# Retiming a software-pipelined decoder trunk: later key scores, sparser gate products, evenly spread queries, sums one row later

**Profile.** One profiled execution on the slowest core, in us unless ns is written; L12 is line 12 of the kernel. 1 busy time (PEld: TensorE's weight loads), 2 busy tenths in 40 slices (PEclk: granted clock), 3 DMA queues, 4 the chain that ended last, 5 costly groups with the idle time before them and its releaser, 6 DMA issues.

```text
span 1951.5 us, 19707 instructions
## 1 busy us (share of the span) xinstructions
PE 1620.0 (83%) x5142; PEld 780.7 (40%) x5142; DVE 1350.1 (69%) x3704; ACT 384.7 (20%) x1192; POOL 1146.7 (59%) x1085
## 2 busy tenths in 40 slices
PE   7998689989887868879888678898997787777777
PEld 3544634444444423434435243344443442222222
DVE  1431487868777777867876777786887788677763
ACT  2321111222121121222211112132211112111111
POOL 2000375545666776645675776655665777777773
PEclk9998899889998979989998799999998899999999
DMA  9666799999999999999999999999999999999996
GB/s 323 255 215 231 284 413 411 401 371 366 413 411 402 399 407 413 411 402 385 391 412 410 407 398 411 411 403 411 365 412 413 410 391 398 409 409 409 409 409 258
DMA packets 216040, 744.44 MB, mean 381 GB/s; under 512 B 21896, under 2 KB 38884, under 8 KB 215928
## 3 DMA queue, kind: packets, MB, share of 16 engines
q0 software_dynamic: 147984, 537.42, 69.5%
q1 hardware_dynamic: 67944, 205.75, 27.5%
HBM read 742.04 MB, written 1.05 MB: 381 GB/s over the span
## 4 chain that ended last, share of the span: by engine, by line
PE 38%; DMA 30%; DVE 13%; issue 10%; POOL 6%; ACT 1%; SPq 0%; POOLq 0%; DVEq 0%; ACTq 0%
DMA rows<-in_peer_v_dram,gidx 20%; PE acc L833 14%; PE pmm L556 13%; POOL rows L1149 6%; DMA wring<-in_nsa_w_v_dram 5%; DVE rows L1537 5%; PE pmm L811 4%; PE pmm L592 2%; DMA rows<-in_peer_u_dram,gidx 2%; DMA wring<-in_w_in_dram 2%; DVE x L1563 1%; PE psc L616 1%; PE paux L544 1%; PE ppo L640 1%; DMA wring<-in_peer_w_q_dram 1%
## 5 line engine op out<-in xcount | busy, mean ns | idle before, releaser
L833 PE MATMUL acc<-rows,diag 128*128 128x512 f32 x1568 | 818.8, 650 | 225.8 <-DMA rows<-in_peer_v_dram,gidx 193.2
L1149 POOL DMA_INDIRECT rows<-in_peer_u_dram,gidx x512 | 565.2, 1104 | 407.2 <-issue 148.4
L1149 POOL DMA_INDIRECT rows<-in_peer_v_dram,gidx x512 | 561.9, 1097 | 178.3 <-issue 140.3
L833 PEld LDWEIGHTS acc<-rows,diag 128*128 128x128 f32 x1568 | 293.3, 202 | 656.7 <-DMA rows<-in_peer_v_dram,gidx 349.0
L556 PE MATMUL pmm<-wring,hT 128*128 128x512 f32 x1024 | 498.2, 607 | 8.8 <-DMA wring<-in_w_in_dram 5.4
L1537 DVE CUSTOM_DVE_ANT_0 rows<-rows,hn 128x1024 f32<-128x1024 f32 x388 | 472.5, 1223 | 9.7 <-DMA rows<-in_peer_u_dram,gidx 1.5
L556 PEld LDWEIGHTS pmm<-wring,hT 128*128 128x128 f32 x1024 | 189.3, 196 | 201.6 <-issue 187.9
L1104 ACT ACTIVATE diag<-ident,wv 128x128 f32<-128x128 f32 x392 | 149.0, 393 | 368.8 <-DVE wv L1556 276.7
L1563 DVE SCALAR_TENSOR_TENSOR x<-rows,wv,x 128x1024 f32<-128x1024 f32 x120 | 154.3, 1286 | 36.4 <-DMA rows<-in_peer_v_dram,gidx 36.2
L1537 DVE CUSTOM_DVE_ANT_0 rows<-rows,pmm 128x1024 f32<-128x1024 f32 x124 | 150.1, 1219 | 36.9 <-DMA rows<-in_peer_u_dram,gidx 35.2
L811 PE MATMUL pmm<-hT,wring 128*128 128x128 f32 x1024 | 129.2, 286 | 13.0 <-DMA wring<-in_peer_w_q_dram 12.3
(11 more groups left out here) (247 smaller groups left out, 1223.0 us busy)
## 6 DMA issues: line engine op xcount, KB each, us to landing
wring<-in_w_in_dram SPq DMA_DIRECT2D x96, 1024.0 KB, 9.6
wring<-in_peer_w_q_dram SPq DMA_DIRECT2D x32, 1024.0 KB, 10.0
wring<-in_w_in_dram SPq DMA_DIRECT2D x16, 1040.0 KB, 9.3
wring<-in_w_out_dram SPq DMA_DIRECT2D x16, 1024.0 KB, 9.2
wring<-in_nsa_w_k_dram SPq DMA_DIRECT2D x8, 1024.0 KB, 31.2
wring<-in_nsa_w_v_dram SPq DMA_DIRECT2D x8, 1024.0 KB, 36.3
rows<-in_peer_u_dram,gidx POOLq DMA_INDIRECT x512, 11.8
rows<-in_peer_v_dram,gidx POOLq DMA_INDIRECT x512, 12.1
```

Source lines behind the costliest of these rows:

```text
L833: last = mmul(acc[:, half, :], diag[:, m % NDIAG, :], rows[:, k, 512 * half:512 * half + 512], start=first, stop=True, skip_group_check=True)
L1149: nc.gpsimd.indirect_dma_start(out=rows[:, k, :], out_offset=None, in_=table.rearrange("l e d -> (l e) d"), in_offset=bass.IndirectOffsetO ...
```

**Old kernel.**

| what | value |
|---|---|
| time, median of 3 runs | 1956.94 us (1954.2 to 1958.48) |
| the profiled execution: time, span | 1953.31 us, 1951.5 us |
| TensorE busy | 1620.0 us (83%) |
| VectorE busy | 1350.1 us (69%) |
| GpSimd busy | 1146.7 us (59%) |
| ScalarE busy | 384.7 us (20%) |
| moved by DMA | 744.44 MB, mean 381 GB/s |
| of it gathers / weights queue | 537.42 MB / 205.75 MB |
| mean granted TensorE clock | 0.937 |

**Task.**

```python
for l in range(DEPTH):                       # 2
    h = rms_norm(x, norm1_g[l])
    proj = h @ w_in[l]                       # 1024 x 7184
    ...                                      # o_fox, o_lru, o_dil, o_nsa
    gates = jax.nn.sigmoid(mg).reshape(B, S, N_BRANCHES, D)
    merged = (gates[:, :, 0] * (o_fox @ w_br_fox[l]) + gates[:, :, 1] * (o_lru @ w_br_lru[l])
              + gates[:, :, 2] * (o_dil @ w_br_dil[l]) + gates[:, :, 3] * (o_nsa @ w_br_nsa[l]))
    x = x + merged @ w_out[l]
    h2 = rms_norm(x, norm2_g[l])
    x = x + peer_ffn(h2, peer_w_q[l], peer_sub_keys[l], peer_u[l], peer_v[l])

# peer_ffn, per block of 128 positions
q = (xb @ w_q).reshape(PEER_BLOCK, PEER_HEADS, 2, PEER_D_KEY // 2)
s = jnp.einsum('thpd,pnd->thpn', q, sub_keys)
v_half, i_half = lax.top_k(s, k)             # k = 16, then the best 16 of 16 x 16 pairs
...
act = jax.nn.gelu(jnp.einsum('td,thkd->thk', xb, u[expert]))
return jnp.einsum('thk,thkd->td', g * act, v[expert])
```

**Change tried.** Six things move. Key scores of a unit come at tick 24 of a unit instead of 16, and the softmax of the selection at 14 instead of 5. Gate products are laid out 2 per 3 ticks instead of 3 per 4. After head 0, the queries of the other seven heads go out at 9 per 4 ticks in one run, where they went at 4 per tick in two bursts. Sums run 16 ticks behind the dots instead of 14. U rows are gathered 8 rows ahead instead of 9. Of the last 12 rows of all, every third (four rows) is summed on VectorE, where all of the last step's rows were summed on TensorE.

```diff
-LEAD = 9
-SUM_AT = 14
+LEAD = 8
+SUM_AT = 16
...
-KEYS_AT = 16
+KEYS_AT = 24
...
 def by_vector(n):
-    return n // (TOPK * PH) < STEPS - 1 and n % TOPK in DVE_ROWS
+    if n // (TOPK * PH) < STEPS - 1:
+        return n % TOPK in DVE_ROWS
+    return n >= TOPK * UNITS - 12 and n % 3 == 0
...
     for i in range(4):
-        gate.append(spread(16, t, 3, 4))
+        gate.append(spread(16, t, 2, 3))
...
-    q = spread(64, out["x"] + 8, 4, 1) + spread(64, 242, 4, 1)
+    q = spread(16, out["x"] + 8, 4, 1)
+    q += spread(112, q[-1] + 1, 9, 4)
...
-assert TK["q"][3][15] < 242 and TK["q"][7][15] < TICKS + TK["gain1"] - EARLY
+assert TK["q"][7][15] < TICKS + TK["hT0"] - 1 - EARLY
...
-                    if -1 <= g < UNITS - 1 and j == 5:
+                    if -1 <= g < UNITS - 1 and j == 14:
                         softmax_exp(g + 1)
```

**Outcome.** New time over old: 1.0035, so close to no change.

| | before | after |
|---|---|---|
| time, median of 15 runs each | 1956.32 us (1952.03 to 1958.48) | 1961.69 us (1958.43 to 1965.44) |
| ratio | | 1.0035, 95% interval 1.0026 to 1.0045: 5 to 9 us slower |
| the profiled execution: time, span | 1953.31, 1951.5 us | 1965.43, 1963.6 us |
| rate of the DMA, 0 to 260 us | 271 GB/s | 248 GB/s |
| TensorE waiting for V rows in the ring | 193.2 us | 144.0 us |

The profiled execution of after lies at the upper end of its runs, 12 us above that of before, more than the 5 to 9 us of the ratio, so differences between the two traces show where time goes and the ratio says how much.

The account below looks back on a forecast made before the run. The memory system was taken to bound the kernel. 1957 - 6 (the middle) + 8 (the opening) - 3 (the end) = 1956 us, set to 1954 us for possible further relief; range 1941 to 1965 us.

Parts of the forecast that it names:

- the step boundaries: Where steps meet: even queries and later sums only shift waits inside a saturated stretch, so no time was charged.
- the opening: Start of the run: unit 1's key scores after head 6 delay VectorE's first dot to about 241; 8 us lost.
- The middle: Overlapped blocks at 370 GB/s where gate products, attention and sums meet: thinner gate products win 6 us over all three.
- The end: Last ten rows: VectorE takes about three in parallel, then the landing of rows limits; 3 us gained instead of 5.
- the block start and the later queries: Might relieve more of the overlapped blocks, which put the likeliest case at 1954 us instead of the summed 1956.

**Why the prediction missed.**

The prediction gave 1954 us and leaned to faster; the ratio is 1.0035 (1.0026 to 1.0045), a median of 1961.69 us against 1956.32. The main cause is the even layout of the queries, the products that compute the next step's queries for its eight heads. Put alone into the kernel before, it made it 13 us slower (ratio 1.0067, 1.0039 to 1.0094); put back into two bursts in the changed kernel, it made that 11 us faster. It costs in two places.

**At the step boundaries, which the prediction had at nothing.** It said that the even queries "only shift waits inside a saturated stretch". That step failed: the boundaries cost about 7 us. With unit 1's key scores moved forward in both, the changed kernel took 0.9999 of the kernel before with even queries and 0.9964 with two bursts. The query weights come through a ring of five slots, and heads 4 to 7 need four loads, three of which go into slots that heads 0 to 3 still read. In the kernel before, head 4 comes 34 ticks after head 3, and from 600 us on TensorE waited for no query weights. With the even layout it follows at once: at the last boundary three loads were issued at 1560.04 and TensorE stood before head 4's products 8.90, 1.09 and 5.66 us; over the run its waits for query weights went from 12.3 to 57.5 us, all of the increase at the three later boundaries.

TensorE's sums of the gathered rows stand behind those products, and a slot of the ring of 16 rows is free for the next U row only when its old row is summed. So GpSimd could not issue: it stood 3.66 and 7.47 us at the last boundary and 6.33 and 4.43 us at the one before, and each of these gathers went out 0.81 or 0.82 us after a sum on TensorE had ended. The DMA rate fell to 385 GB/s in the window from 1100 to 1200 us (before 404) and to 383 from 1600 to 1700 us (before 396). At the first later boundary the same waits did not lower it (399 GB/s, before 400), although with the even layout alone it fell there too, to 379. A saturated queue hides a wait only as long as requests for it are still issued. The even layout also puts the second head's key scores later at each boundary, but GpSimd waited for a selection only once in the run, before its first gather.

ScalarE and VectorE stood as well, 19.26 us for the queries and 10.09 us for the tanh of the dots behind them, but GpSimd had begun to issue again by then. The Trainium skill, page "Perfetto Trace Analysis", section "Tensor Engine Instruction (MATMUL, LD_WEIGHTS)", has ScalarE, VectorE and GpSimd as strict first-in first-out, with TensorE able only to pull weight loads ahead. The trace agrees: the argument of that tanh was ready at 1581.07, and it ran at 1596.44, behind the copies of two heads' queries.

**In the opening, where the prediction had the mechanism and the size.** It charged 8 us because the key scores of unit 1 (the second head, whose selection VectorE does before its first dots) would run after head 6, so that VectorE's first dot would slip from 216 to about 241 us with seven fewer rows in flight. The dot started at 245.96 us, and GpSimd had issued 9 gathers instead of 16 when it stood, for 22.94 us where it had stood 16.41. With only these key scores moved forward to after head 1, the changed kernel took 1956.24 us, 7 us less. The DMA rate up to 260 us was 248 GB/s against 271.

**The middle, by a lever that does not work alone.** It took 6 us for thinner gate products, from one window (400 to 500 us) at 370 GB/s. In the changed kernel that window read 392, and the windows of the two later blocks 406, 403, 403 and 394 (before 396, 399, 389 and 409). Together that is about 8 us at full rate, an estimate from these ten windows, so the size was near. But with the gate products thinned alone the kernel was slower, ratio 1.0039 (1.0020 to 1.0058): the first block rose to 398 GB/s, and the windows of the later blocks fell to 392, 389, 377 and 393. And with the even queries alone, gate products untouched, the first block rose further, to 409. So that window moves with other changes of order as well, and the prediction generalised from the block with the deepest dip. Why the later blocks lost is open. The thinner layout also puts what follows in a step up to 8 ticks later, and no run here had one without the other.

**The end.** 3 us were expected from VectorE taking some of the last rows. Alone this gave 0 to 4.5 us (ratio 0.9988); in the changed kernel it took 11.4 us from the last V row's issue to the closing addition, instead of 16.7.

**The sum.** The prediction had 8 us for the opening, nothing for the boundaries, 9 us back for the middle and the end, and 2 us more back because the block start and the later queries might help. Measured were about 7 us lost in the opening, 7 lost at the boundaries and 7 won by everything else, each give or take about 3 us by the intervals of the ratios.

**What remains.** With two bursts and early key scores, the changed kernel stands 7 us below the kernel before (ratio 0.9964, 0.9952 to 0.9977). The last rows explain about 2 of these, and thinner gate products alone cost. So the later sums, the shorter lead of U rows and the later key scores and softmax must earn the rest, alone or together with the gate products, or the early key scores themselves, which stand two heads earlier than in the kernel before. None of them was run by itself on the kernel before; this is argued, not shown.

**What to carry to other kernels.**

Before work is spread or moved earlier, look up which buffers feed it and when their slots come free: with a five-slot ring and four loads to a half, the gap between the two halves was the time in which the second half was loaded, and closing it cost 7 us at the boundaries. Ask too what stands behind the stalled work on the same engine: here it was the sums that free the slots of the row ring, and through them the gathers stopped. In programs laid out on a common clock, check the start apart from the steady part, since an order that is harmless at full depth (unit 1's scores after head 6) left 9 gathers issued there instead of 16 and cost 7 us. And price a change of schedule on every repetition of a stage: with the gate products thinned alone, the first block gained and the whole lost.

**What was not expected of the hardware.**

A 1 MB load of query weights reached the ring in about 9.6 us by the median of the issues, where 1 MB at the 411 GB/s of the saturated stretch is 2.6 us; the loads share the engines with the gathers. Of three loads issued together at 1560.04, the last ended TensorE's wait at 1580.65: 3.1 MB in 20.6 us, 153 GB/s by estimate. The Trainium skill, page "DMA: Bandwidth & Descriptors", section "Queues, rings and completion order", says that each DMA engine takes turns between its queues by packets, which fits that number. No run here varied the number of queues, so it is not shown.

The start of the first queries moved by several microseconds between executions in which the work ahead of it was the same: 189.08 us in the kernel before, 193.28 us with the even queries alone. In the changed kernel it was 196.01 us, and with its queries in bursts, which come later than this point, 191.19 us. A part of the opening's 6 MB fewer in the two traces is of that kind, and the ratio of the timed runs settles its price.
